# Attention first on ScalarE while it lags, and the memory's weights loaded by whole rows

## The diff under test

The order on ScalarE: while the dense work on TensorE is over 12 us ahead of the pace of the next attention score unit, ScalarE takes the attention unit too when both could start. The weights `xa_wk`, `xa_wv` and `xa_wq` are loaded by 128 whole rows per chunk and no longer by 128 columns of all rows. So `mk` and `mv` add up over their eight chunks in banks 4 to 7 and are copied out by four wide copies at the end, and the other fills of this stage share banks 0 to 3. `MEM_FROM` goes from 100 to 90, which also sets by when the setup of the state space is spread. The first two loads of keys and values of attention (`kv` 0 and 1) come later.

```diff
--- before.py
+++ after.py
@@ -124,6 +124,7 @@
         self.slot = {}
         self.spent = {}
         self.holder = {}
+        self.sums_after = []
 
     def banks(self, units, ring):
         n = 0
@@ -354,11 +355,17 @@
     fills = [("mk", n) for n in range(8)] + [("mq", n) for n in range(8)] + [("mf", kc, hp) for kc in range(8) for hp in range(2)]
     fills += [("mv", n) for n in range(8)] + [("mo", h, mb, half) for half in range(2) for h in range(4) for mb in range(2)]
     for key in fills:
-        units = [("fill",) + key, (key[0] + "e",) + key[1:]]
+        units = [("fill",) + key]
+        if key[0] not in ("mk", "mv"):
+            units.append((key[0] + "e",) + key[1:])
+        elif key[1] == 7:
+            units += [(key[0] + "e", j) for j in range(4)]
         if key[0] != "mf" and last_fill(chunk_of(key)) == key:
             c = chunk_of(key)
             units += [("mwl", c + 8)] if c + 8 < 32 else []
         out.append(units)
+        if key == ("mv", 1):
+            out.append([("kv", 0), ("kv", 1)])
     return out
 
 
@@ -408,7 +415,7 @@
 for _t in range(7):
     SPLIT.append(SPLIT[-1] + 78)
 SPLIT[-1] = len(STEPS) + 3
-MEM_FROM = 100
+MEM_FROM = 90
 LATE_CASTS = (("ga", 0, 1), ("ga", 0, 5), ("out", 0, 0, 1), ("out", 0, 3, 1), ("up", 0, 1, 1), ("up", 0, 5, 1), ("up", 0, 9, 1))
 
 
@@ -441,9 +448,10 @@
             sets = []
             P.banks(first, [0, 1, 2, 3, 4, 5])
             done = len(first)
-            first += [("memld",), ("mwl", 0), ("mwl", 1), ("kv", 0), ("kv", 1), ("memn",)] + [("mwl", c) for c in range(2, 8)]
+            P.sums_after = [P.holder.get(b) for b in (4, 5)]
+            first += [("memld",), ("mwl", 0), ("mwl", 1), ("memn",)] + [("mwl", c) for c in range(2, 8)]
         first.append(("fill", "ip", t, n))
-        if F:
+        if F and ("ie", (F - 1) // 16, (F - 1) % 16) not in first[-40:]:
             first.append(("ie", (F - 1) // 16, (F - 1) % 16))
         if F % 4 == 0 and F:
             first.append(("st", (F - 4) // 16, (F - 4) % 16 // 4))
@@ -487,12 +495,18 @@
         if F % 12 == 8 and F < 70:
             first.append(("cast", casts.pop(0), ("pe_f", "ip", t, n)))
         if F > MEM_FROM + 1:
+            group = 0
             while mem and (n_mem - len(mem)) * (16 * NT - 2 - MEM_FROM) <= n_mem * (F - MEM_FROM - 1):
                 first += mem.pop(0)
-    first += [("ie", NT - 1, 15), ("st", NT - 1, 3)]
+                if group == 0:
+                    first.append(("ie", t, n))
+                group += 1
+    if ("ie", NT - 1, 15) not in first[-40:]:
+        first.append(("ie", NT - 1, 15))
+    first.append(("st", NT - 1, 3))
     for m in mem:
         first += m
-    P.banks(first[done:], [0, 1, 2, 3, 4, 5, 6, 7])
+    P.banks([u for u in first[done:] if u[1:2] not in (("mk",), ("mv",))], [0, 1, 2, 3])
 
     line, tail = branch_line()
     second = [("meet", "in"), ("kv", 2), ("kv", 3)] + merge(line, range(0, SPLIT[0]))
@@ -646,6 +660,7 @@
 AHEAD = 3
 LEAD = 10
 BUS = 280.0
+BEHIND = 12.0
 SHARE = {"ga": 1.0, "out": 1.0, "up": 1.0, "dn": 1.0}
 
 
@@ -694,10 +709,12 @@
     table, bus = None, 0.0
     busy, tiled = {}, False
     dense = 0.0
+    score = min(u[1] for u in queue["pe"][1] if u[0] == "qk")
     pace = pacing(queue["pe"][0])
     out = {e: list(head) for e in queue}
     for _ in range(sum(len(q) for e in queue for q in queue[e])):
         best = None
+        late = score < len(STEPS) and dense - pace[score] > BEHIND
         for e in queue:
             heads = []
             for n, q in enumerate(queue[e]):
@@ -713,7 +730,7 @@
                 continue
             soon = min(h[0] for h in heads)
             heads = [h for h in heads if h[0] <= soon]
-            h = max(heads, key=lambda z: z[1]) if e in ("pe", "dve") else min(heads, key=lambda z: z[1])
+            h = max(heads, key=lambda z: z[1]) if e in ("pe", "dve") or e == "act" and late else min(heads, key=lambda z: z[1])
             if best is None or h[0] < best[0]:
                 best = (h[0], e, h[1], h[2])
         assert best is not None
@@ -723,6 +740,8 @@
         us = time_of(e, u)
         if e == "pe" and n == 0:
             dense += us
+        if u[0] == "qk":
+            score = u[1] + 1
         if e == "pe":
             t += 0.1 if u[0] == "qk" or tiled == "qk" else 0.0
             tiled = u[0]
@@ -949,7 +968,7 @@
     th = [[carve(work, 36 * KB + 2 * KB * i, [128, TT], F32) for i in range(2)]] * (NT - 1) + [[Aw[:, i, :] for i in range(2)]]
 
     mst = [r3([128, 512], BF16) for _ in range(2)] + [carve(att_mem, 30 * KB + KB * i, [128, 512], BF16) for i in range(2)]
-    wqT = [carve(att_mem, KB * o_, [128, D], BF16) for o_ in (2, 4, 6, 10, 12, 14, 18, 20)]
+    wqT = carve(att_mem, 0, [128, 8, D], BF16)
     memx = carve(att_mem, 42 * KB, [128, 2, D], F32)
     mwb = [carve(att_mem, o_ * KB, [128, 1024], BF16) for o_ in (22, 50, 34, 36, 38, 40, 42, 44)]
     xnm = carve(att_mem, 26 * KB, [128, 2, D], BF16)
@@ -1030,7 +1049,7 @@
         rows = {"mk": wk_d, "mv": wv_d, "mq": wq_d, "mo": wo_d}[k].rearrange("(kc p) n -> p kc n", p=128)
         if k == "mo":
             return rows[:, 2 * a[0]:2 * a[0] + 2, 512 * a[1]:512 * a[1] + 512], 2
-        return rows[:, :, 128 * a[0]:128 * a[0] + 128], 8
+        return rows[:, a[0]:a[0] + 1, :], 1
 
     def chunk_view(c):
         k = 2 if MEM_CHUNKS[c][0] == "mo" else 8
@@ -1164,6 +1183,12 @@
             if k == "dn" and a[3]:
                 for w in need("pe", landed(("dn", a[0], a[1], a[3])), ("pool_am", a[0], 15 if a[3] == 1 else 21)):
                     pe.wait_ge(*w)
+            elif k in ("mk", "mv"):
+                o = g = None
+                if a[0] == 0:
+                    before = [z for held in P.sums_after for z in freed(held)] + [("act_set", "H3"), ("dve_set", "g3")]
+                    for w in need("pe", *(before if k == "mk" else [("act_mem", "mk", 3)])):
+                        pe.wait_ge(*w)
             else:
                 base = key[:4] if k == "dn" else key
                 for w in need("pe", *(freed(prior[base]) or (behind_attention(base) if prior[base] is None else []))):
@@ -1249,8 +1274,9 @@
                 for w in need("pe", ("act_mem", "mt", 7), ("mw%d" % (c % 8), c)):
                     pe.wait_ge(*w)
                 wv = chunk_view(c)
-                for kc in range(8):
-                    mm = pe.matmul(o[:, 0:NMEM], lhsT=wv[:, kc, :], rhs=memhT[:, kc, :], start=(kc == 0), stop=(kc == 7))
+                for m in range(8):
+                    mm = pe.matmul(ps[4 + m // 2][:, 256 * (m % 2):256 * (m % 2) + 256], lhsT=wv[:, m, :], rhs=memhT[:, n, :],
+                                   start=(n == 0 and m % 2 == 0), stop=(n == 7), skip_group_check=True)
                 mm.then_inc(*done)
             elif k == "mq":
                 c = chunk_of(key)
@@ -1260,17 +1286,17 @@
                 transposes(o.bitcast(BF16), lambda i: wv[:, i, :], ident_bf[:]).then_inc(*done)
             elif k == "mf":
                 kc, hp = a
-                for w in need("pe", ("act_mem", "mq", 7), ("act_mem", "mk", 7)):
+                for w in need("pe", ("act_mem", "mq", 7), ("act_mem", "mk", 3)):
                     pe.wait_ge(*w)
                 for hh in range(2):
                     for c2 in range(2):
                         ch = 2 * (2 * hp + hh) + c2
-                        mm = pe.matmul(o[:, 256 * hh:256 * hh + 256], lhsT=wqT[ch][:, kc * 128:(kc + 1) * 128], rhs=memKT[:, ch, :], start=(c2 == 0), stop=(c2 == 1))
+                        mm = pe.matmul(o[:, 256 * hh:256 * hh + 256], lhsT=wqT[:, ch, kc * 128:(kc + 1) * 128], rhs=memKT[:, ch, :], start=(c2 == 0), stop=(c2 == 1))
                 mm.then_inc(*done)
             elif k == "mo":
                 h, mb, half = a
                 c = chunk_of(key)
-                for w in need("pe", ("act_mem", "mv", 7), ("mw%d" % (c % 8), c)):
+                for w in need("pe", ("act_mem", "mv", 3), ("mw%d" % (c % 8), c)):
                     pe.wait_ge(*w)
                 wv = chunk_view(c)
                 for c2 in range(2):
@@ -1633,16 +1659,16 @@
                     act.wait_ge(*w)
                 act.activation(out=memhT[:, kc, :], in_=bank("mt", kc).bitcast(BF16)[:, 0:256], func=AF.Copy, scale=gcols[:, 3, kc:kc + 1]).then_inc(*up("act_mem", "mt", kc))
             elif k in ("mke", "mve"):
-                n = a[0]
-                for w in need("act", ("pe_f", k[:2], n)):
+                j = a[0]
+                for w in need("act", ("pe_f", k[:2], 7)):
                     act.wait_ge(*w)
                 dst = memKT if k == "mke" else memVT
-                act.activation(out=dst[:, n, :], in_=bank(k[:2], n)[:, 0:NMEM], func=AF.Copy).then_inc(*up("act_mem", k[:2], n))
+                act.activation(out=dst[:, 2 * j:2 * j + 2, :], in_=ps[4 + j].rearrange("p (n m) -> p n m", n=2), func=AF.Copy).then_inc(*up("act_mem", k[:2], j))
             elif k == "mqe":
```

(4 more changed lines are left out.)

## The program it belongs to

```python
def reference(x, mem, ...):
    h = rms_norm(x, norm_mix_pre)
    q, k, v, u, gate_logits = jnp.split(h @ w_in, splits, axis=-1)      # 1024 -> 4096
    gate_attn, gate_ssm = jnp.split(jax.nn.sigmoid(gate_logits + b_gate), 2, axis=-1)
    o_attn = stick_breaking_attention(q, k, v)                          # 8 heads x 64, causal
    o_ssm = s5_branch(u, ...)                                           # 32 groups x 64 complex states
    merged = gate_attn * (o_attn @ w_branch_attn) + gate_ssm * (o_ssm @ w_branch_ssm)
    x = x + rms_norm(merged @ w_out, norm_mix_post)
    h = rms_norm(x, norm_xa_pre)
    mem_n = rms_norm(mem, norm_mem)
    xa = memory_cross_attention(h, mem_n, xa_wq, xa_wk, xa_wv, xa_wo)   # 4 heads x 256
    x = x + rms_norm(xa, norm_xa_post)
    f = conv_ffn(rms_norm(x, norm_ffn_pre), ffn_w_up, ffn_conv_w, ffn_conv_b, ffn_w_down)
    return x + rms_norm(f, norm_ffn_post)

def memory_cross_attention(h, mem_n, wq, wk, wv, wo):
    q, k, v = h @ wq, mem_n @ wk, mem_n @ wv                            # split into 4 heads
    scores = jnp.einsum('bqhd,bmhd->bhqm', q, k) * (XA_HEAD_DIM ** -0.5)
    p = jax.nn.softmax(scores, axis=-1)
    return jnp.einsum('bhqm,bmhd->bqhd', p, v).reshape(b, s, D_MODEL) @ wo
```

## The kernel as it stood

| what | value |
|---|---|
| time before, median of 3 runs | 3235.64 us |
| the profiled execution's own time | 3240.42 us |
| its span on the slowest core | 3238.8 us |
| TensorE (PE) busy | 2952.1 us, 91% |
| ScalarE (ACT) busy | 2497.9 us, 77% |
| VectorE (DVE) busy | 2116.7 us, 65% |
| mean granted TensorE clock, by core | 0.972 to 0.976 |
| chain of waits that ended last | PE 68%, ACT 11%, issue 8%, DMA 7%, DVE 5% |

### One profiled run, no edit

One profiled execution on the slowest core, in us unless ns is written; L12 is line 12 of the kernel. 1 busy time (PEld: TensorE's weight loads), 2 busy tenths in 40 slices (PEclk: granted clock), 3 DMA queues, 4 the chain that ended last, 5 costly groups with the idle time before them and its releaser, 6 DMA issues.

```text
span 3238.8 us, 55526 instructions; the slowest of 8 cores (3221.2 to 3238.8 us)
## 1 busy us (share of the span) xinstructions
PE 2952.1 (91%) x16971; PEld 1326.3 (41%) x16971; DVE 2116.7 (65%) x3841; ACT 2497.9 (77%) x3161; POOL 438.6 (14%) x612
## 2 busy tenths in 40 slices
PE   4998777799899999999999999999999999999789
PEld 2445455334343434343444433333434343433344
DVE  3772189467855785578657864777478846783476
ACT  5565478788778887888888888888888888888452
POOL 1002100011210021012101120112011200121012
PEclk9999989899999999999999999999999999999899
DMA  8778986585945343534363435333534263334243
GB/s 230 160 203 141 189 127 144 136 184 129 174 136 180 103 124 109 199 90 115 121 205 102 117 98 187 117 101 101 195 111 127 89 195 123 97 102 153 86 118 111
DMA packets 477815, 447.81 MB, mean 138 GB/s; under 512 B 54824, under 2 KB 448184, under 8 KB 474424
## 3 DMA queue, kind: packets, MB, share of 16 engines
q1 hardware_dynamic: 426480, 409.52, 42.9%
q0 software_dynamic: 50880, 34.71, 8.6%
q10 hardware_dynamic: 168, 0.04, 0.0%
HBM read 424.29 MB, written 80.74 MB: 156 GB/s over the span
## 4 chain that ended last, share of the span: by engine, by line
PE 68%; ACT 11%; issue 8%; DMA 7%; DVE 5%; POOL 1%; SPq 0%; ACTq 0%; DVEq 0%; POOLq 0%
PE pp L1438 7%; PE pp L1339 6%; PE pp L1441 6%; PE pp L1148 5%; PE pp L1348 5%; PE pp L1423 4%; PE pp L1152 4%; PE pp L1157 4%; PE pp L1391 4%; PE pp L1286 3%; PE pp L1138 3%; PE pp L1294 3%; PE pp L1192 2%; ACT att_mem L1596 2%; DMA q_s<-work 2%
## 5 line engine op out<-in xcount | busy, mean ns | idle before, releaser
L1604 ACT ACTIVATE att_mem<-pp 128x1024 bf16<-128x1024 f32 (+2 forms) x576 | 548.7, 953 | 190.5 <-PE pp L1441 184.9
L1589 ACT ACTIVATE att_mem<-pp 128x1024 bf16<-128x1024 f32 (+2 forms) x576 | 548.2, 952 | 183.9 <-PE pp L1391 66.5
L1596 ACT ACTIVATE att_mem<-att_mem 128x1024 bf16<-128x1024 bf16 (+2 forms) x576 | 566.1, 983 | 0.4
L1961 DVE TENSOR_TENSOR att_mem<-att_mem 128x1024 bf16<-128x1024 bf16 (+3 forms) x512 | 333.2, 651 | 328.2 <-ACT att_mem L1596 325.1
L1438 PE MATMUL pp<-att_mem,ntri 128*128 128x512 bf16 (+3 forms) x1152 | 329.5, 368 | 41.6 <-ACT att_mem L1596 39.4
L1339 PE MATMUL pp<-work 128*128 128x512 bf16 x1300 | 335.4, 380 | 19.6 <-DVE work L2130 12.8
L2215 POOL TENSOR_TENSOR work<-work 128x512 bf16<-128x512 f32 x176 | 227.4, 1322 | 798.9 <-ACT work L1709 659.4
L1148 PE MATMUL pp<-work 128*128 128x512 bf16 x1300 | 335.0, 380 | 0.0
L1441 PE MATMUL pp<-att_mem,nones 128*128 128x512 bf16 (+2 forms) x1088 | 308.0, 365 | 0.0
L2124 DVE SCALAR_TENSOR_TENSOR work<-pp,cols,work 128x511 f32<-128x511 f32 x352 | 260.6, 740 | 13.5 <-ACT work L1703 12.9
L1423 PE MATMUL pp<-att_mem 64*128 64x512 bf16 (+3 forms) x1152 | 217.0, 372 | 54.2 <-ACT att_mem L1604 51.4
(11 more groups left out here) (277 smaller groups left out, 4905.2 us busy)
## 6 DMA issues: line engine op xcount, KB each, us to landing
work<-up_bf SPq DMA_DIRECT2D x176, 512.0 KB, 5.4
work<-x SPq DMA_DIRECT2D x64, 512.0 KB, 7.7
work<-w_in_bf SPq DMA_DIRECT2D x32, 1024.0 KB, 8.6
work<-down_bf SPq DMA_DIRECT2D x32, 1024.0 KB, 5.4
work<-w_out_bf SPq DMA_DIRECT2D x16, 1024.0 KB, 8.1
work<-xq_bf SPq DMA_DIRECT2D x16, 1024.0 KB, 6.8
work<-xo_bf SPq DMA_DIRECT2D x16, 1024.0 KB, 6.2
out<-work SPq DMA_DIRECT2D x32, 512.0 KB, 3.7
```

The source lines that it names most:

```text
L1589: act.activation(out=ew_sb[n % 4][:, :, c0:TT], in_=pz[:, :, c0:TT], func=AF.Exp).then_inc(*up("act_e", n))
L1596: act.activation(out=sp_sb[n % 2][:, :, c0:TT], in_=ew_sb[n % 4][:, :, c0:TT], func=AF.Ln, bias=1.0).then_inc(*up("act_sp", n))
L1604: act.activation(out=ew_sb[n % 4][:, :, c0:TT], in_=pz[:, :, c0:TT], func=AF.Exp).then_inc(*up("act_w", n))
L1961: dve.tensor_tensor(out=rn[:, :, c1:TT], in0=ro[:, :, c1:TT], in1=s_[:, :, c1:TT], op=ALU.add).then_inc(*up("dve_R", n))
```

## Measured

Faster: a run takes 0.55% less time than it did.

The changed kernel takes 3220.26 us (median of 5 runs), the kernel before 3236.14 us beside it. The ratio is 0.9945, with a 95% interval of 0.9928 to 0.9961: faster by about half a per cent, and clear of the noise. The profiled execution took 3215.65 us, its span on the slowest core is 3214.1 us.

A forecast was written before the change was run, and what follows sets the result against it. The prediction held that TensorE should set the first stage's end but doesn't, and that TensorE is about 96% busy after 700 us. Its sum was 3235.6 - 19 + 3 - 5, or about 3215 us, range 3190 to 3240 us.

The forecast's parts named there:

- The 5 us for ScalarE's order between 600 and 700 us: 600 to 700 us, where ScalarE is fullest beside an idle TensorE: the new order once attention lags saves 5 us.
- nothing afterwards: After 700 us: ScalarE's new order saves nothing, as TensorE is already about 96% busy there.
- The 19 us for the first stage: About 256 to 388 us, projection fills beside weight folding: of 29 us lost on TensorE, 19 us are saved.
- 3 us for a squeezed setup and fewer banks: First stage: state space setup squeezed into fewer fills, and four banks where the fills had eight, cost 3 us.
- The mechanism named: First stage: long whole-row pieces and loads ten fills sooner end the wait for xa_wq and shrink the store's.
- The way to the other side: Projection fills tied to ScalarE's evictions by four banks, dense evictions delayed all the way: about 15 us added, 3251 us.

## Afterwards

### Why the prediction was right in its total and wrong in its steps

The time was forecast as 3215 us within 3190 to 3240 us, and it came out at 3220.26 us. The two steps that gave this total both failed, in opposite directions, so that the total was hit by luck.

**The main cause of the gain is the order on ScalarE, through the end of the kernel.** With dense work always first on ScalarE, attention fell behind TensorE's dense work. When tile 6's dense work was done, attention still had steps to go, and tile 7 could not start: its branch projection needs the attention output. For some 40 us TensorE had only the chain of the last steps, 27 us of work in 45 us and a granted clock of 0.50 for 30 us. Attention first while it lags ends it before tile 6 does, and the last tile takes 209.5 us instead of 258.9. The change without this rule, attention first on ScalarE while it lags, took 3253.3 us beside 3248.8 us of the kernel before in the same series, and kept a last tile of 259.0 us; the rule put alone into the kernel before took 3217.1 us in that series, with a last tile of 210.6 us.

- **The 5 us for ScalarE's order between 600 and 700 us, and nothing afterwards.** This step failed, in place and in size. That stretch has less TensorE work after the change (78.0 us busy for 82.9), and the way from the end of the state space to tile 6's store became 24.9 us longer. Most of this is no price: TensorE is busy 20.0 us more in it (2239.2 us for 2219.2), with work that stood in the last tile before. Its idle time there rose by 3.2 us (99.2 for 96.0), where the step had counted on less waiting. Then come the 49.4 us of the last tile. The ground given for "nothing afterwards" was TensorE at about 96% in the middle; but a busy middle doesn't say which of two woven streams is behind when the weaving ends. The page of before had it, with TensorE at 7 tenths in its third slice from the end, about 2996 to 3077 us.
- **Which part of the 49.4 us is waiting.** TensorE's own idle time in the last tile falls from 42.2 us to 23.9, about 18 us. The other part is TensorE's busy time in it, 216.6 us before and 185.2 us after, about 31 us less. Of this, 20.0 us turn up in the tiles ahead, where attention's last matmuls and some of the dense work now lie: 115 matmuls fewer start in the last tile (949 for 1064), 58 of them attention's. That the rest, about 11 us, is the lower clock is argued from the granted clock, 0.90 for the last tile before and 0.96 after on the slowest cores. The Trainium skill, in "TensorE: Matmul & The Clock Gate", Part 1, says that the throttled state is the default and activity releases it; the trace agrees, with 0.50 where TensorE was busy 9.2 and 8.6 of 15 us, and 1.00 in the full stretches.
- **The 19 us for the first stage, less 3 us for a squeezed setup and fewer banks.** This step failed too: from fill 80 on the stage took 169.2 us for 163.1. The mechanism named was real, as the wait for the query weights is gone and a chunk of them lands in 7.1 us for 16.3. But other waits stood right behind. Whole rows with the old start gave nothing that can be told from noise (162.6 us for 163.1); in that run SyncE's queue and a buffer behind it held ScalarE. The earlier start then cost 6.6 us: the first of six weight chunks was issued 1.7 us ahead of the memory tokens, the tokens landed after 17.0 us for 7.6, ScalarE waited for them in its fixed order, and TensorE had a hole of 16.5 us. With the chunks held back until the tokens had landed the hole was 7.1 us and the stage 158.3 us.
- **The squeezed setup.** Its cost is not shown apart from the rest. Fills 80 to 90 take 33.7 us for 25.8, with 4.04 us of waiting for ScalarE; but the other 3.9 us go with setup work that stood after fill 90 before, and there it had a wait for ScalarE of 3.28 us as well. What the four banks cost was not tried by itself.
- **DMA packets.** The software queue's packets in the stage fell from 27136 to 5632, and its share of the DMA engines from 50.9% to 35.4%. The Trainium skill, in "DMA: Bandwidth & Descriptors", Specifications, puts the least transfer for line rate at 512 B; the trace agrees in direction, with 24576 fewer packets under 512 B over the kernel (54824 to 30248) and the chunk's landing in 7.1 us for 16.3. But it shows also that a faster load isn't a shorter stage.
- **The way to the other side.** It was that four banks tie each projection fill to ScalarE's evictions and that attention first delays the evictions of the dense work all the way, about 15 us together. The tiles up to tile 6 did become 24.9 us longer, but by moved work for the most part: TensorE waits only 3.2 us more in them.

### What to carry to other kernels

When two streams of work are woven together, look where each one ends: the one that outlives the other runs its chain alone, at the end, with idle gaps and at a lower clock, and a fixed preference on one engine, harmless in every tile, decides which one that is. Before moving a group of loads, look at what an in-order engine waits for in the middle of them, and issue that load first. A wait that heads the chain is only worth its length less that of the next wait behind it.

### What the runs showed of the hardware

A 1 MB load took 7.5 to 7.6 us to land where the casting loads were issued behind it, and 17.0 and 18.0 us when the first of six 256 KB casting loads had been issued 1.7 us ahead of it on another queue. In the changed kernel a 512 KB store of the keys, which took 13.9 us to land, had been issued ahead of it as well; holding back the casting loads was enough to bring 7.6 us back, with the store still ahead. And the time that SyncE needs to issue the state space's loads of 128 KB varied widely: 23.0 us for six with whole rows and the old start, 17.0 us for eight in the kernel before, and 4.1 us for eight in the changed kernel. No term of the prediction had it, and what decides it was not tried.
